# Encoder layer: queries' sums and products earlier, a fourth buffer of exponentials, output weights in the token buffer

### What does this kernel compute?

```python
h = rmsnorm(x, ffn1_pre)
x = x + 0.5 * rmsnorm((silu(h @ wg1) * (h @ wu1)) @ wd1, ffn1_post)     # D 1024, D_FF 2816

h = rmsnorm(x, mix_pre)
q, k, v, gu, gv, qm = split(h @ w_in)                                   # 512 128 128 512 512 512
q = rope(rmsnorm(q per head of 64, q_norm)); k = rope(rmsnorm(k per head, k_norm))
br_attn = softmax(q k^T / 8) v @ w_proj_attn                            # 8 query heads, 2 kv heads, all 4096 keys
br_gmlp = (gelu(gu) * (w_s rmsnorm(gelu(gv)) + b_s)) @ w_proj_gmlp      # chunks of 128
br_mem  = softmax(qm km^T / sqrt(128)) vm @ w_proj_mem                  # 4 heads, 256 memory tokens
g = sigmoid(h @ w_branch_gate + b_branch_gate)                          # 3 x 1024
x = x + rmsnorm((g0*br_attn + g1*br_gmlp + g2*br_mem) @ w_out, mix_post)

h = rmsnorm(x, ffn2_pre)
x = x + 0.5 * rmsnorm((silu(h @ wg2) * (h @ wu2)) @ wd2, ffn2_post)
```

### What does the change do?

- The queries' squares are summed block by block as they come; in tiles 1 to 3 the queries are multiplied before the memory queries, and the order of the work on VectorE and ScalarE follows.
- The exponentials go round four buffers instead of three; the fourth is the rotary table's buffer `rgain`, whose next table is loaded after the last attention product of the tile.
- The second half of the output weights lies in the token buffer `htok` in all tiles; the tokens of the next layer are written when the last product with it is done (`wh`).
- The last block's token norm takes the root on ScalarE instead of VectorE's Newton steps.
- In the last tile, blocks 0 and 1 are normalised and transposed after the second block of `add_wo`, and the gate and up products start with three column groups of those two blocks.

```diff
-NP = 3
+NP = 4
@@ unit_plan
-        load(("qm", tb), 2, ("qm", tb, 3))
-        load(("q", tb), 2, ("q", tb, 3))
+        for name in ("q", "qm") if tb else ("qm", "q"):
+            load((name, tb), 2, (name, tb, 3))
...
-        if tb == 0:
-            load(("wo", tb, 1), 2, ("wo", tb, 3))
@@ buffers
-        mx = sb("mx", [128, NP, 1024], BF16)
+        mx = sb("mx", [128, 3, 1024], BF16)
+        def prob(n):
+
+            if n % NP < 3:
+                return mx[:, n % NP, :]
+            return rgain[:, :, :].rearrange("p b n -> p (b n)").bitcast(BF16)
...
-            if key[0] == "wo" and key[1] and key[2]:
-                return AT[:, 14:22, :]
+            if key[0] == "wo" and key[2]:
+                return htok[:, :, :].rearrange("p b n -> p (b n)").rearrange("p (k n) -> p k n", k=8)
@@ pe: project (memory_queries is the old loop over qm, as a function)
+                if tb == 0:
+                    memory_queries()
                 loaded("q", tb)
                 for b in range(4):
...
-                    if b == 0:
+                    if tb and b == 0:
+                        transposes(name, 2, "T2", RING_T)
+                    if b == (2 if tb else 0):
                         transposes(name, 3, "T2", RING_T)
...
+                if tb:
+                    memory_queries()
@@ pe: attend
-                                                 rhs=mx[:, n, a * 512:(a + 1) * 512], start=(a == 0), stop=(a == 1))
+                                                 rhs=prob(n)[:, a * 512:(a + 1) * 512], start=(a == 0), stop=(a == 1))
...
-                                             rhs=mx[:, n, a * 512:(a + 1) * 512], start=(kb == 0), stop=(kb == 31))
+                                             rhs=prob(n)[:, a * 512:(a + 1) * 512], start=(kb == 0), stop=(kb == 31))
@@ pe: wo
-                    for a, k0, k1 in ((0, 0, 7), (1, 0, 7), (0, 7, 8), (1, 7, 8)) if b == 0 else ((0, 0, 8), (1, 0, 8)):
+                    for a, k0, k1 in (((0, 0, 7), (1, 0, 7), (0, 7, 8), (1, 7, 8)), ((0, 0, 8), (1, 0, 8)),
+                                      ((0, 0, 8), (1, 0, 8)), ((1, 0, 8), (0, 0, 8)))[b]:
...
+                        if b == 3 and a == 1:
+                            i.then_inc(s["wh"], T.up("wh", tb))
@@ pe: the last tile
-            for b in range(3):
-                transposes(name, b, "T4", [4, 5, 6, 7])
+            for b in range(2):
+                transposes(name, b, "T4", [0, 1])
             e.wait_ge(s["hT"], T.at("hT", name, 1))
-            for j in range(2):
+            for j in range(3):
...
-            transposes(name, 3, "T4", [4, 5, 6, 7])
+            for b in range(2, 4):
+                transposes(name, b, "T5", [6, 7])
@@ act: project
                 root(("gv", tb), 4)
+                if tb:
+                    root(("x2", tb - 1, 3))
...
+                if tb == 0:
+                    memory_queries(0, 1, 2, 3)
                 for b in range(4):
                     e.wait_ge(s["q"], T.at("q", tb, b))
...
-                    if tb == 0 and b == 0:
+                    if tb == 0 and b == 2:
                         k_square(NA - 1)
-                    if tb == 0 and b == 3:
                         root_of("k", NA - 1, 8, "krd", NA - 1)
+                if tb:
+                    memory_queries(0)
                 root_of("q", tb, 32, "qrd", tb, 3)
+                if tb:
+                    memory_queries(1, 2, 3)
@@ act: attend
-                    e.activation(out=mx[:, n % NP, :], in_=ps[:, b:b + 2, :].rearrange("p a n -> p (a n)"),
+                    e.activation(out=prob(n), in_=ps[:, b:b + 2, :].rearrange("p a n -> p (a n)"),
@@ dve: tok_x2
-                if b < 3 or tb == NB - 1:
-                    recip(("x2", tb, b))
-                else:
-                    newton(("x2", tb, b), 1)
+                recip(("x2", tb, b))
+                if b == 0:
+                    e.wait_ge(s["wh"], T.at("wh", tb))
+                    if tb == 0:
+                        e.wait_ge(s["kh"], T.at("kh"))
@@ dve: project (values is the old code for gv, as a function; q_sums takes blocks, and recip_of has left it)
                 toks(name[1], 2)
-                for b in range(3):
-                    evict(name, b, hT, dst_gain)
-                toks(name[1], 3)
-                evict(name, 3, hT, dst_gain)
+                evict(name, 0, hT, dst_gain)
+                evict(name, 1, hT, dst_gain)
                 if tb == 0:
+                    evict(name, 2, hT, dst_gain)
+                    toks(name[1], 3)
+                    q_sums(0, 0)
+                    evict(name, 3, hT, dst_gain)
                     gain("k", NA - 1)
...
+                    values()
+                    q_sums(0, 1)
                     v_copy(NA - 1, 0)
+                    q_sums(0, 2)
                     v_copy(NA - 1, 1)
                     k_sums(NA - 1)
                     recip_of("k", NA - 1, 8)
                     k_rope(NA - 1)
+                    recip_of("q", 0, 32)
                     gain("q", 0)
-                q_sums(tb)
-                if tb:
+                else:
+                    gain("q", tb)
+                    toks(name[1], 3)
+                    evict(name, 2, hT, dst_gain)
+                    q_sums(tb, 0, 1)
+                    evict(name, 3, hT, dst_gain)
+                    q_sums(tb, 2, 3)
+                    values()
+                    recip_of("q", tb, 32)
                     q_rope(tb, 0)
@@ dve: k_rope, behind the products that free the bank
+                if t == NA - 1:
+                    q_sums(0, 3)
@@ dve: after the output product
-                    if b in (2, 3):
+                    if tb < NB - 1 and b in (2, 3):
                         tok_x2(tb, b - 2)
+                    if tb == NB - 1 and b == 1:
+                        tok_x2(tb, 0)
+                        tok_x2(tb, 1)
+                        evict(("x2", tb), 0, hT, 16)
+                        evict(("x2", tb), 1, hT, 16)
@@ sp
-                    ev = ("kvr", before[1], 1) if before[0] == "k" else ("qr", before[1], 3)
+                    ev = ("kvr", before[1], 1) if before[0] == "k" else ("pv", before[1], GROUPS - 1, 1)
...
+                    e.wait_ge(s["wo1"], T.at("wo1", 0))
+                    e.dma_start(out=kept["wo"][1], in_=htok[:, :, :].rearrange("p b n -> p (b n)")
+                                ).then_inc(s["kh"], T.up("kh", by=16))
+                    keep("wo", 0)
@@ pool
+                    e.wait_ge(s["tr"], T.at("tr", ("x1", NA - 1), 3))
+                    e.dma_start(out=htok[:, :, :].rearrange("p b n -> p (b n)"), in_=w_out[1]
+                                ).then_inc(s["wo1"], T.up("wo1", 0, by=16))
...
+                        if jj == 5:
+                            if tb == 1:
+                                e.wait_ge(s["kh"], T.at("kh"))
+                            e.wait_ge(s["tr"], T.at("tr", ("x2", tb - 1), 3))
+                            e.dma_start(out=htok[:, :, :].rearrange("p b n -> p (b n)"), in_=kept["wo"][1]
+                                        ).then_inc(s["wo1"], T.up("wo1", tb, by=16))
...
-                        if g == 0:
-                            e.wait_ge(s["dn"], T.at("dn", NA + tb - 1, 3, 1))
-                            e.dma_start(out=AT[:, 14:22, :].rearrange("p k n -> p (k n)"), in_=kept["wo"][1]
-                                        ).then_inc(s["wo1"], T.up("wo1", tb, by=16))
```

More of the change, by code:

```diff
@@ L363, in gate_up @@
                         loaded("wu" if up else "wg", 0 if t == 1 else t, j // 2)
-                    take(*ring_of(t), ("u" if up else "g", t, j), end)
+                    take(*(("E", [0, 1, 2, 3, 4, 5]) if t == NA + NB - 1 and j < 3 else ring_of(t)),
+                         ("u" if up else "g", t, j), end)
                 p = bank("u" if up else "g", t, j)
@@ L463, in project, with memory_queries @@
                         transposes(name, b - 2, "T2", RING_T)
[L464 to L472, removed]
+                def memory_queries():
+                    loaded("qm", tb)
+                    for m in range(4):
+                        p = take("G", RING_G, ("qm", tb, m), ("qmt", tb, m))
+                        for k in range(8):
+                            i = e.matmul(p[:, :], lhsT=weights(("qm", tb), 8)[:, k, m * 128:(m + 1) * 128],
+                                         rhs=hM[:, k, :], start=(k == 0), stop=(k == 7))
+                        i.then_inc(s["qm"], T.up("qm", tb, m))
+                        if tb == 0 and m == 1:
+                            transposes(name, 2, "T2", RING_T)
+                if tb == 0:
+                    memory_queries()
                 loaded("q", tb)
@@ L524, in attend @@
                     for x, (h, kb) in enumerate(steps_of(g - 1)):
-                        n = step_no(tb, g - 1, x) % NP
+                        n = step_no(tb, g - 1, x)
                         if not kb:
@@ L658, in pe @@
```

(84 more changed lines are left out.)

### What does the profiler show before the change?

The page is one execution under the profiler, slowest core; times in us unless marked ns, Lnnn a source line. Parts: engine busy times, 40 slices in busy tenths (PEclk is TensorE's granted clock), DMA queues, the critical chain, the costliest instruction groups (busy, mean ns, idle before and its releaser), DMA issues.

```text
span 2493.5 us, 35214 instructions; the slowest of 8 cores (2469.7 to 2493.5 us)
## 1 busy us (share of the span) xinstructions
PE 2319.9 (93%) x11328; PEld 1028.4 (41%) x11552; DVE 1033.8 (41%) x1779; ACT 1037.5 (42%) x1500; POOL 181.1 (7%) x342
## 2 busy tenths in 40 slices
PE   6999999999999999777788999998999989999898
PEld 2444545454545454332234333443333443333443
DVE  4114534352535342433157343456334573443512
ACT  2122223221222221368824677443776246774311
POOL 1110010101010100000000000000000100000010
PEclk9999999999999999999999999999999999999999
DMA  9874696969495848392176520466311655203471
GB/s 203 139 116 118 142 198 152 167 152 167 106 161 113 158 95 150 93 192 76 35 169 119 93 69 18 148 143 111 68 44 43 208 104 98 68 26 119 127 128 42
DMA packets 70590, 291.47 MB, mean 117 GB/s; under 512 B 7952, under 2 KB 8208, under 8 KB 62096
## 3 DMA queue, kind: packets, MB, share of 16 engines
q0 software_dynamic: 48096, 204.10, 44.8%
q1 hardware_dynamic: 22320, 85.10, 10.1%
HBM read 426.14 MB, written 32.51 MB: 184 GB/s over the span
## 4 chain that ended last, share of the span: by engine, by line
PE 82%; DVE 5%; DMA 5%; issue 4%; ACT 4%; DVEq 0%; ACTq 0%; SPq 0%; POOL 0%; POOLq 0%
PE ps L370 34%; PE ps L397 18%; PE ps L541 9%; PE ps L551 6%; PE ps L520 5%; DMA wun<-wu 2%; ACT mx L807 2%; PE ps L573 2%; PE ps L334 1%; PE ps L344 1%; PE ps L587 1%; PE ps L407 1%; PE ps L459 1%; DMA wun<-b_pr 1%; DMA xr<-xin 1%
## 5 line engine op out<-in xcount | busy, mean ns | idle before, releaser
L370 PE MATMUL ps<-hT,wun 128*128 128x512 bf16 (+1 forms) x3814 | 880.5, 382 | 25.7 <-DVE sg L1370 10.1
L807 ACT ACTIVATE mx<-ps 128x1024 bf16<-128x1024 f32 x528 | 513.6, 1022 | 155.3 <-PE ps L520 130.6
L370 PEld LDWEIGHTS ps<-hT,wun 128*128 128x128 bf16 x3904 | 383.4, 99 | 471.0 <-issue 42.5
L397 PE MATMUL ps<-wd,AT 128*128 128x512 bf16 x1893 | 432.2, 379 | 2.3
L731 ACT ACTIVATE sg<-ps 128x512 f32<-128x512 f32 x198 | 118.0, 596 | 553.0 <-PE ps L370 547.2
L397 PEld LDWEIGHTS ps<-wd,AT 128*128 128x128 bf16 x1936 | 188.9, 98 | 225.6
L973 DVE TENSOR_TENSOR AT<-sg,ps 128x512 bf16<-128x512 f32 x176 | 120.6, 687 | 387.5 <-PE ps L370 378.3
L541 PE MATMUL ps<-mx,V 128*128 128x512 bf16 x987 | 258.3, 381 | 8.7 <-issue 4.0
L520 PE MATMUL ps<-QO,KT 64*128 64x512 bf16 x1024 | 176.7, 382 | 39.2 <-ACT mx L807 37.2
L551 PE MATMUL ps<-hM,wun 128*128 128x512 bf16 x756 | 182.7, 384 | 18.1 <-ACT AT L862 12.1
L683 ACT ACTIVATE junk<-ps 128x1024 bf16<-128x1024 f32 (+1 forms) x76 | 67.6, 890 | 276.0 <-PE ps L397 209.1
(11 more groups left out here) (169 smaller groups left out, 1772.2 us busy)
## 6 DMA issues: line engine op xcount, KB each, us to landing
wun<-wg POOLq DMA_DIRECT2D x121, 512.0 KB, 7.2
wun<-wu POOLq DMA_DIRECT2D x121, 512.0 KB, 9.0
xr<-xin SPq DMA_DIRECT2D x64, 512.0 KB, 8.7
wun<-b_bg POOLq DMA_DIRECT2D x18, 1024.0 KB, 5.6
wun<-b_pr POOLq DMA_DIRECT2D x18, 512.0 KB, 5.7
x1s<-xr SPq DMA_DIRECT2D x16, 512.0 KB, 2.6
xr<-x1s SPq DMA_DIRECT2D x16, 512.0 KB, 9.0
out<-xr SPq DMA_DIRECT2D x16, 512.0 KB, 2.6
```

Of the source, the lines that this page charges most:

```text
L370: i = e.matmul(p[:, n0:n1], lhsT=weights(key, 8)[:, k, c * 128:(c + 1) * 128], rhs=src[:, k, n0:n1], start=(k == 0), stop=(k == 7))
L397: i = e.matmul(p, lhsT=act_t(t, j)[:, b * 128:(b + 1) * 128], rhs=wd[:, j, a * 512:(a + 1) * 512], start=(j == 0), stop=(j == NJ - 1))
L807: e.activation(out=mx[:, n % NP, :], in_=ps[:, b:b + 2, :].rearrange("p a n -> p (a n)"), func=AF.Exp, scale=SC_M if kb is None else SC_A) ...
```

### What were the times without the change?

| | before |
|---|---|
| device time, median of 3 runs | 2492.62 us (2486.9 to 2640.13) |
| profiled execution: its time, span of its slowest core | 2495.08 us, 2493.5 us |
| TensorE (PE) busy | 2319.9 us, 93% |
| ScalarE (ACT) busy | 1037.5 us, 42% |
| VectorE (DVE) busy | 1033.8 us, 41% |
| PE busy in 1060 to 1122 us, in 1122 to 1184, in 1184 to 1247 | 47.46 of 62, 47.76 of 62, 48.85 of 63 us |
| ACT busy in the same three | 37.23, 51.20, 52.38 us |
| PE busy in 1434 to 1496 us (tile 1) | 60.56 of 62 us |

### What was expected?

TensorE, busy 93% of the span, was taken as the bound, so only its idle time could be won. Five savings summed to 36 us, less some 3 for waits returning elsewhere: 2459 us, range 2442 to 2480.

### Did it help?

Faster: a run takes 1.1% less time than it did.

| | before | after |
|---|---|---|
| device time, undisturbed runs | 2486.9, 2489.16, 2492.62 us | 2460.81, 2461.44 us |
| profiled execution: its time, span of its slowest core | 2495.08, 2493.5 us | 2460.81, 2459.3 us |
| spans of the eight cores, median | 2478.1 us | 2449.2 us |
| TensorE busy | 2319.9 us | 2323.8 us |

The ratio is 0.9893, 95% interval 0.9873 to 0.9914: about 27 us faster, which is within 2%. Two executions of the changed kernel, 2583.52 and 2598.03 us, had the cores of one die at a lower clock, as one of the kernel before (2640.13) had; they are left out.

The account below looks back on a forecast made before the run.

Parts of the forecast that it names:

- the output weights: Output weights' loads: 4.3 us of waiting go, and 1 MB less collides with the merge's weights, about 2 us.
- the last tile: Last tile: its two first blocks pass earlier, its end still hangs on the last block; 2 us of token waits saved.
- The fourth buffer: First mixer tile's attention: ScalarE's 17.3 us wait for products goes, part returns as waits for scores; about 10 us saved.
- The first mixer tile's opening: There the queries' sums move ahead of the rotary table's wait, rotation starts at about 1056.4 instead of 1065.64; about 9 us.
- The openings of the later tiles: Tiles two to four: the stalls for the first gated product, 10.1 us, go; about 9 us saved.
- The 2 us expected in the merges: Part of the output weights' term: 1 MB less collides with the merge's weights, about 2 us.
- The way in which the time could have ended on the other side: Tokens wait for the output product, rotary table for the last attention product, 4 us each per tile; buffer gives nothing: 2496 us.

### Why was the prediction right, and where it was wrong?

The prediction was 2459 us in a range of 2442 to 2480, as a sum of five savings, 36 us less 3. The changed kernel took 2460.81 and 2461.44 us, 1.1% less than before. The direction and the size of the whole were right, but all five terms were put too high, and two of them, the output weights and the last tile, brought next to nothing. That the sum came within 2 us is in part luck: it was counted down from 2492.62 us, while the median of the runs compared is 2489.16. So about 27 us were saved where 33 were forecast.

The main cause of the gain is three stalls outside TensorE's own work, each taken away by itself: ScalarE's wait for a free probability buffer in the attention of the first mixer tile, TensorE's wait for a tanh of the gates in that tile's opening, and its wait for the first gated product in the openings of the three later tiles. With these three parts undone together, and all else as changed, the kernel took 0.9998 of the time before (0.9984 to 1.0011). TensorE's own work did not shrink: it was busy 2319.9 us before and 2323.8 after.

The fourth buffer was put at about 10 us; 8.5 were measured. The mechanism was as said. In the first mixer tile's attention ScalarE had waited 17.3 us for products to free a buffer. That wait went to nothing, and 9.3 us came back as ScalarE's waits for scores and 2.3 as its waits for gates (means of the cores), since TensorE issues scores, products and gates in one order. Those waits account for 5.7 us; the other 2.7 lie in ScalarE's busy time in the stretch, which fell from 139.8 to 137.1 us, and no run gives the cause of that. The prediction had one cycle of three groups go from 7.2 us to 6.7; it went from 7.39 to 6.92. Over 68 groups 0.5 us a cycle would be 11 us, and the stretch gained less because not every group runs at this pace. With three buffers put back alone the stretch took 167.5 us again, against 159.0. In the later tiles, where TensorE sets the pace, the attention took 197 us either way.

The first mixer tile's opening was put at 9 us; 6.7 were measured. The mechanism was as said: the sums of the queries stood on VectorE behind a wait of 8 us for the rotary table, and the root and the first tanh behind them. With VectorE's order alone put back, the opening took 69.1 us instead of 62.7. The rotation did start 8.9 us earlier, counted from the opening's start (median of the cores, 48.1 us before and 39.2 after). The term was mis-sized because it took this lead for time saved: the waits for rotated queries behind it rose from 2.7 to 6.4 us on the mean of the cores, so that the table's arrival still bounded the opening. And it was read from the slowest core, which waited 12.1 us for the tanh where the mean of the eight was 10.0; on that core the opening did become 9.1 us shorter.

The openings of the later tiles were put at 9 us; 7.1 were measured, and 7.8 came back with their order alone put back. The number is near, the way to it was not as said. The stall for the gated product did not go, it fell from 3.3 or more to 1.2 us a tile; what holds the rest was not followed up. In the second and the third opening new waits for transfers took the place of most of that, 3.7 us for the next tile's activations and 2.0 for the memory queries' weights, and these openings gained 1.9 and 0.3 us. The fourth gained 4.9, more than the 2.1 us of the stall, because TensorE's granted clock no longer fell there on seven of the eight cores (median of the cores' mean clocks 0.962 before, 1.000 after). With the new order and the output weights' second half in its old place the three openings took 189.7 us, against 200.5 before and 193.4 with the change, so a part of this term's gain was given back to the next one.

The step that failed is the one on the output weights, put at 4.3 + 2 = 6.3 us. In place the gain was there: the wait of 4.3 us for their second half went, and the first mixer tile's merge and output product took 4.9 us less. But with the second half put back in its old place alone, the kernel took 0.9896 of the time before (0.9872 to 0.9919), against 0.9893 with the change (0.9873 to 0.9914). These intervals alone would leave room for some us; by the stretches the place gained 3.8 us in the first mixer tile and lost 2.5 to 3.9 in the openings and merges of the later ones, so little or nothing was left.

The prediction counted the wait at the weights and not what else moved with it. One loss is in the queues: a store of the first half, which waits for those weights to land, stood in SyncE's queue ahead of the load of the next tile's activations. With that load alone moved ahead of the store, the next opening took 61.7 us, against 65.3 in the changed kernel and 63.1 and 64.1 in two others that differ from it elsewhere. The other loss is a wait for weights in the third opening, 1.8 to 2.5 us on the mean of the cores. Every kernel with the new place has it, in the new order of the openings and in the old one; the two with the old place, the kernel before and the changed kernel with this part put back, have none. So the place brings it. That it does so because the ring of weight units is filled in another phase, when one load of the first mixer tile leaves it, was only argued. The 2 us expected in the merges, from fewer bytes that collide, were worked out from no row, and they did not come: the merges took 1.1 us more in all, and in the second of them the wait for projection weights rose from 0.3 to 2.2 us on the mean of the cores (0.5 with the old place).

The last tile was put at 2 us; 0.4 were measured. TensorE's waits for tokens there fell from 7.6 to 4.3 us on the mean of the cores, but its waits for transposed tokens rose from 2.2 to 3.3, and a new wait of 0.9 us stood at the down product; the two last blocks end the stretch as before.

The way in which the time could have ended on the other side, tokens that wait for the output product and a rotary table that waits for the last attention product, did not show: the output products took 13.4 us in every tile, and behind the first opening VectorE waited neither for a table nor, with the tokens, for an output product. The 2496 us given for it is also not the sum of its terms: 2459, 10 for the buffer and 4 for each of the two waits in four tiles make 2501, or 2497 with the table in three tiles.

### What carries over to other kernels?

A buffer more is worth only what its wait leaves after the next wait in the same cycle: follow one cycle through the engines' orders and multiply, rather than take the total of the wait (17.3 us of wait were 8.5 of time). When a load is moved earlier, look at what stands behind it in every queue it touches; a store that waits for it may hold the next tile's load. And take the size of a stall from all the cores, not from the slowest one: the first opening became 9.1 us shorter there and 6.7 by the median.

### What did the runs show of the hardware?

A short stall of TensorE can cost more than its length, by the clock granted behind it. Before the change the output product of tile 0 stood behind a wait of 4.33 us. TensorE's timeline of the kernel before, and the busy time there in slices of 10 us:

```profile
1295.71 16.36 PE L587 MATMUL ps<-wun,AT 128*128 128x512 bf16 x63 [4.33 <-DMA wun<-w_out]
```

```profile
core 2: us, PE busy (x) PEld busy (x) DVE busy (x) ACT busy (x) POOL busy (x), PEclk, DMA share, GB/s
...
1280.00:1290.00 10.00, 7.65 (x32) 2.77 (x32) 8.96 (x14) 0.00 (x0) 0.53 (x1) 1.00 0.94 168
1290.00:1300.00 10.00, 5.37 (x16) 1.88 (x16) 4.26 (x7) 0.00 (x0) 0.53 (x1) 0.69 0.98 221
1300.00:1310.00 10.00, 9.95 (x46) 4.45 (x46) 4.60 (x6) 6.06 (x11) 0.00 (x0) 0.97 0.67 235
```

After the change the wait was 1.16 us, and the same product ran from 1276.53 to 1290.50 us:

```profile
1276.50:1290.50 14.00, 13.97 (x64) 6.20 (x64) 8.45 (x11) 7.68 (x15) 0.53 (x1) 1.00 1.02 263
```

The fourth mixer tile's opening shows the same. On core 3, before and after the change, with the busy time of TensorE first and the clock third from the end:

```profile
1995.00:2060.00 65.00, 58.26 (x299) 27.42 (x300) 42.47 (x79) 23.16 (x41) 7.16 (x13) 0.95 0.61 108
```

```profile
1972.00:2034.00 62.00, 57.41 (x309) 27.36 (x308) 46.92 (x75) 29.18 (x56) 5.27 (x10) 1.00 0.63 114
```

By the median of the cores the stalls in this opening summed to 6.5 us before and 4.6 after, 1.9 less, but it became 4.9 us shorter; the mean clock rose from 0.962 to 1.000. And in the kernel with the activations' load ahead of the store the stalls of the second opening fell by 2.0 us (6.5 to 4.5), the stretch by 3.6, with the clock from 0.974 to 1.000. The clock accounts for the remainder, as the eight cores of the changed kernel show in its third opening, where all run the same code: length less waits was 57.3 us on the two cores whose mean clock was 1.000, 59.0 or 59.1 on the four at 0.973 to 0.975, and 60.7 on the two at 0.950. What brings the fall is not the sum of the waits alone: the two cores at full clock had waited 6.1 and 6.2 us in this opening, and one at 0.973 only 4.9.

The same load took much longer with more transfers under way. The 1 MB load of the activations took 13.4 us before the change and 24.2 after it (median of the cores); 13.8 in the changed kernel with the output weights' second half in its old place; 25.6 when it was issued 8.7 us earlier still. On core 3 three other transfers were under way at its issue before the change, and six after it. The Trainium skill, "DMA: Bandwidth & Descriptors", section "Queues, rings and completion order", says that each DMA engine takes the queues in turn, packet by packet; no run here isolates that, but the lengths agree with shared engines.
